# Loads and work moved across the stage borders of a trunk layer: projections, attention, routing

## What was changed

The first attention unit's buffers, the constants of attention, and lambda's vectors are allocated before the projections, most of them as parts of buffers that hold other data only later. The projections' SyncE loads them when it reaches segment 4 of 6, after waiting for the stores of the segments that they are read from. Lambda's stage is gone, and its operations are done within attention. The attention's exponentials, its second unit's queries and keys, and its ring of past keys lie in the space of w_out and w_q; the loads of these weights are issued at the end of attention, w_out after the last prompt weights are transposed, w_q after the last past scores. Attention no longer waits for the last sample outputs to be stored; routing waits where it reads or overwrites them. In routing the loads for row tile 0 come first, and the first sample's scores, exponentials and values follow row tile 0's product with w_out.

```diff
 def project(nc, io, sems, ident, bank, ahead):
...
+                if c == AHEAD_AT:
+                    load_inputs_ahead(sp, io, *ahead)
+                    for slot in range(3):
+                        sp.wait_ge(h_stored[slot], stores(V, V[0] + 1, 0, slot))
+                        sp.wait_ge(qkT_stored[slot], stores(QK, V[0] + 1, 0, slot))
+                    load_made_ahead(sp, io, *ahead)
...
+def load_inputs_ahead(sp, io, space, loaded):
+    sp.dma_start(space["pages"][:, :], io["page_table"]).then_inc(loaded["pages"], 16)
+    sp.dma_start(space["lams"][:, :, :, :].rearrange("p a b d -> p (a b) d"),
+                 io["lams"].partition_broadcast(P)).then_inc(loaded["lams"], 16)
...
+    sp.dma_start(space["strip"][:, 0, :], io["strips"][0, :, :]).then_inc(loaded["unit"], 16)
+def load_made_ahead(sp, io, space, loaded):
+    sp.dma_start(space["q"][:, :], io["qkT"][0, :, 0:SEQ]).then_inc(loaded["unit"], 16)
+    sp.dma_start(space["k"][:, :], io["qkT"][4, :, 0:SEQ]).then_inc(loaded["unit"], 16)
+    sp.dma_start(space["v"][:, :, :], io["va"][0:SEQ, 0:P].rearrange("(j p) e -> p j e", p=P)).then_inc(loaded["unit"], 16)
...
 def attend_both(nc, io, sems, ident, bank, neg_lam, ahead, weights, past_o, handed):
+        in_w_out, in_w_q = (t[:, :, :].rearrange("p k d -> p (k d)") for t in weights)
+        q = [first["q"], in_w_out[:, 0:SEQ]]
+        k = [first["k"], in_w_out[:, SEQ:2 * SEQ]]
+        v = [first["v"], sb("v1", [P, QT, P])]
+        e = in_w_out[:, 2 * SEQ:8 * SEQ].rearrange("p (r m s) -> p r m s", r=3, m=2)
+        kbuf = [in_w_q[:, r * 4 * SEG:(r + 1) * 4 * SEG].rearrange("p (j h t) -> p j h t", j=4, h=4) for r in range(R)]
...
-            load_unit(0)
...
+            sp.wait_ge(wT_in_psum, group_before[N])
+            sp.dma_start(weights[0][:, :, :], io["w_out"].rearrange("(k p) c -> p k c", p=P)).then_inc(handed["w_out_loaded"], 16)
+            sp.wait_ge(scored, CHUNKS)
+            sp.dma_start(weights[1][:, :, :], io["w_q"].rearrange("(k p) c -> p k c", p=P)).then_inc(handed["w_q_loaded"], 16)
...
+            sp.wait_ge(past_o_ready, DB)
+            sp.dma_start(io["mix"][NT - DQ:NT, 0:SEG], os_[:, :]).then_inc(handed["last_past_o_stored"], 16)
...
-            store(DB - 1)
-            pool.wait_ge(past_o_stored, 16 * DB)
...
 # VectorE in attention: lambda's products and sums, then the first scores, then the rest of lambda
+            dve.wait_ge(lams_loaded, 16)
+            nc.vector.tensor_tensor(prod[:, :, :], lams[:, :, 0, :], lams[:, :, 1, :], ALU.mult).then_inc(lam_step, 1)
...
+            for n in range(2):
+                bias_scores(n, 0)
+                bias_scores(n, 1)
+            dve.wait_ge(lam_exps_ready, 1)
+            nc.vector.tensor_tensor(diff[:, :], lam_exps[:, 1:2], lam_exps[:, 0:1], ALU.subtract).then_inc(lam_step, 1)
...
 def sample_and_route(nc, io, sems, ident, bank, weights, chosen, picksT, past_o, handed):
+            sp.dma_start(x_rows[:, :], io["x"][T * P:T * P + P, :]).then_inc(x_loaded, 16)
             load_k(0)
+            sp.dma_start(qs[:, :, :], io["qkT"][8:12, :, SEQ:NT].rearrange("h p t -> p h t")).then_inc(new_loaded, 16)
+            sp.dma_start(kn[:, :, :], io["qkT"][12:16, :, SEQ:NT].rearrange("h p t -> p h t")).then_inc(new_loaded, 16)
...
 # TensorE, front(n): after the product with w_out
-                if n < DB:
+                if n == 0:
+                    past_scores(0)
+                elif n < DB:
                     past_values(n)
-                if n + 1 < DB:
+                if 0 < n < DB - 1:
                     past_scores(n + 1)
...
+                if n == 0:
+                    transpose_past_exps(0, 0)
+                    transpose_past_exps(0, 1)
+                    past_values(0)
+                    past_scores(1)
...
-            pe.wait_ge(new_loaded, 32)
-            past_scores(0)
-            transpose_past_exps(0, 0)
-            transpose_past_exps(0, 1)
             front(0)
...
 # ScalarE in routing
-            act.wait_ge(m_loaded, 16)
-            act.wait_ge(new_loaded, 32)
-            act.dma_start(w_out[:, :, :], io["w_out"].rearrange("(k p) c -> p k c", p=P)).then_inc(w_out_loaded, 16)
-            act.dma_start(w_q[:, :, :], io["w_q"].rearrange("(k p) c -> p k c", p=P)).then_inc(w_q_loaded, 16)
             act.dma_start(sub_keys[:, :, :, :], io["sub_keys"]).then_inc(sub_keys_loaded, 16)
...
 # VectorE in routing
+            norm_mixed(0)
             past_blocks()
-            norm_mixed(0)
-            bias_past(0)
             add_residual(0)
             invert_norm(0)
+            bias_past(0)
...
         phase(project, ident, bank)
-        phase(lambda_column, neg_lam)
-        phase(attend_both, ident, bank, neg_lam)
```

More of the change, by code:

```diff
@@ L82, in _, with project @@
             sp.wait_ge(pad_zeroed, 16)
-def project(nc, io, sems, ident, bank):
+AHEAD_AT = 4
+def project(nc, io, sems, ident, bank, ahead):
     with ExitStack() as ctx:
@@ L410 @@
 UNITS = 4
[L413 to L449, removed]
@@ new lines, in first_unit, with sb, sem @@
+def first_unit(ctx, nc, chosen, y_tok_space, sub_keys):
+    def sb(name, shape, dt=F32):
+        return ctx.enter_context(nc.sbuf_tensor(f"{name}_ps", shape, dt))
+    def sem(name):
+        return nc.alloc_semaphore(name=f"{name}_ps")
+    expert, pick_gate = chosen[0][:, :, :].rearrange("p q k -> p (q k)").bitcast(F32), chosen[1][:, :, :].rearrange("p q k -> p (q k)")
+    keys = sub_keys[:, :, :, :].rearrange("p h c n -> p (h c n)")
+    space = {"q": y_tok_space[:, 0:SEQ], "k": y_tok_space[:, SEQ:2 * SEQ], "v": sb("v0", [P, SEQ // P, P]),
+             "strip": keys.rearrange("p (m c) -> p m c", m=2), "pages": sb("pages", [1, DB * PAGES], I32),
+             "qs": pick_gate[:, 0:4 * NS].rearrange("p (h t) -> p h t", h=4),
+             "lams": pick_gate[:, 4 * NS:4 * NS + 4 * HD].rearrange("p (a b d) -> p a b d", a=2, b=2),
+             "kn": expert[:, 0:4 * NS].rearrange("p (h t) -> p h t", h=4),
+             "second": expert[:, 4 * NS:4 * NS + 1],
+             "sel": expert[:, 4 * NS + 1:4 * NS + 1 + 4 * DQ].rearrange("p (h q) -> p h q", h=4)}
+    loaded = {"unit": sem("unit_loaded0"), "consts": sem("consts_loaded"), "pages": sem("pages_loaded"), "lams": sem("lams_loaded")}
+    return space, loaded
@@ new lines, in load_inputs_ahead @@
+def load_inputs_ahead(sp, io, space, loaded):
+    sp.dma_start(space["pages"][:, :], io["page_table"]).then_inc(loaded["pages"], 16)
+    sp.dma_start(space["lams"][:, :, :, :].rearrange("p a b d -> p (a b) d"),
+                 io["lams"].partition_broadcast(P)).then_inc(loaded["lams"], 16)
+    sp.dma_start(space["second"][:, :], io["second_map"]).then_inc(loaded["consts"], 16)
+    sp.dma_start(space["sel"][:, :, :], io["sel_a"]).then_inc(loaded["consts"], 16)
+    sp.dma_start(space["strip"][:, 0, :], io["strips"][0, :, :]).then_inc(loaded["unit"], 16)
@@ new lines, in load_made_ahead @@
+def load_made_ahead(sp, io, space, loaded):
+    sp.dma_start(space["q"][:, :], io["qkT"][0, :, 0:SEQ]).then_inc(loaded["unit"], 16)
+    sp.dma_start(space["k"][:, :], io["qkT"][4, :, 0:SEQ]).then_inc(loaded["unit"], 16)
+    sp.dma_start(space["v"][:, :, :], io["va"][0:SEQ, 0:P].rearrange("(j p) e -> p j e", p=P)).then_inc(loaded["unit"], 16)
+    sp.dma_start(space["qs"][:, :, :], io["qkT"][0:4, :, SEQ:NT].rearrange("h p t -> p h t")).then_inc(loaded["consts"], 16)
+    sp.dma_start(space["kn"][:, :, :], io["qkT"][4:8, :, SEQ:NT].rearrange("h p t -> p h t")).then_inc(loaded["consts"], 16)
@@ L452, with attend_both @@
 PR = P // 4
 C_A = PAGES // 4
-def attend_both(nc, io, sems, ident, bank, neg_lam):
+def attend_both(nc, io, sems, ident, bank, neg_lam, ahead, weights, past_o, handed):
     with ExitStack() as ctx:
@@ L491, in attend_both @@
             rden_steps.append(rden_steps[-1] + (3 if is_a(n) else 1))
[L493 to L497, removed]
+        first, first_loaded = ahead
+        in_w_out, in_w_q = (t[:, :, :].rearrange("p k d -> p (k d)") for t in weights)
+        q = [first["q"], in_w_out[:, 0:SEQ]]
+        k = [first["k"], in_w_out[:, SEQ:2 * SEQ]]
+        v = [first["v"], sb("v1", [P, QT, P])]
+        strip = [first["strip"], sb("strip1", [P, 2, SEQ])]
+        lams, prod = first["lams"], sb("lam_prod", [P, 2, HD])
+        dots, lam_exps, diff = sb("lam_dots", [P, 2]), sb("lam_exps", [P, 2]), sb("lam_diff", [P, 1])
+        e = in_w_out[:, 2 * SEQ:8 * SEQ].rearrange("p (r m s) -> p r m s", r=3, m=2)
         wT = sb("weights_T", [P, 2, QT, P])
@@ L504, in attend_both @@
         gate = sb("gate", [P, 2 * N + CHUNKS + DB])
-        kbuf = [sb(f"keys{r}", [P, 4, 4, P]) for r in range(R)]
+        kbuf = [in_w_q[:, r * 4 * SEG:(r + 1) * 4 * SEG].rearrange("p (j h t) -> p j h t", j=4, h=4) for r in range(R)]
         vbuf = [sb(f"values{r}", [P, 4, SEG]) for r in range(R)]
@@ L512, in attend_both @@
         v_new = sb("v_new", [DQ, SEG])
-        qs = sb("q_new", [P, 4, NS])
```

(98 more changed lines are left out.)

## The computation

```python
def diff_attn_prompt(qa, ka, va, lam):       # mixer A, 4 heads, 8 row tiles of 128
    ...
        w = diff_weights(diff_scores(qi, k, d, d >= 0), lam)   # softmax(map 1) - lam * softmax(map 2)
        return jnp.einsum('bhqk,bkhe->bqhe', w, v)
def diff_attn_sample(qa, ka, va, cache_k, cache_v, page_table, lam):   # 8 samples x 4 tokens
    kp = cache_k[page_table]                 # 32 pages of 128 keys each, gathered
    ...
def reference(...):
    lam = exp(sum(lambda_q1 * lambda_k1)) - exp(sum(lambda_q2 * lambda_k2)) + lam_init
    qa, ka, va, qb, kb, vb = project(hp, norm1_g, w_in, ...)
    oa = diff_attn_prompt(qa, ka, va, lam)
    ob = dilated_prompt(qb, kb, vb)
    hp = x + concat(rms_norm(oa) * (1 - lam_init), ob) @ w_out
    x2 = rms_norm(hp)
    q = x2 @ w_q                              # then scores with sub_keys, top 16 of 128, twice,
    s = einsum('thcd,hcnd->thcn', q, sub_keys)  # top 16 of the 256 sums, gates by softmax
    hp = hp + sum over the chosen experts of gate * gelu(x2 . u[expert]) * v[expert]
    # the same for the 32 sample tokens, with the dilated window state of mixer B (state_b_k, state_b_v)
```

## Baseline

| | before |
|---|---|
| time, median of 3 | 3398.7 us |
| profiled execution, its own time | 3406.61 us |
| profiled execution, span of the trace | 3404.9 us |
| TensorE matmuls busy | 3049.2 us (90%) |
| VectorE busy | 2648.7 us (78%) |
| ScalarE busy | 1196.1 us (35%) |
| GpSimd busy | 1262.9 us (37%) |
| mean DMA rate | 292 GB/s |

### Profiler output for the unedited kernel

One profiled execution on the slowest core, in us unless ns is written; L12 is line 12 of the kernel. 1 busy time (PEld: TensorE's weight loads), 2 busy tenths in 40 slices (PEclk: granted clock), 3 DMA queues, 4 the chain that ended last, 5 costly groups with the idle time before them and its releaser, 6 DMA issues. The chain is left out here.

```text
span 3404.9 us, 56974 instructions
## 1 busy us (share of the span) xinstructions
PE 3049.2 (90%) x20007; PEld 2554.0 (75%) x20007; DVE 2648.7 (78%) x6155; ACT 1196.1 (35%) x2248; POOL 1262.9 (37%) x1184
## 2 busy tenths in 40 slices
PE   6999689898389884774999999999999999999998
PEld 5788445555266653674889898999999998989897
DVE  6545456453069999995899898989898989989898
ACT  5544244554133332995323131322222222313131
POOL 0000123333000000001465656666565656565654
PEclk9999789999699997998999999999999999999999
DMA  4322689998688846379999999999999999999997
GB/s 155 119 70 74 210 315 371 347 349 276 246 293 296 310 158 223 100 198 322 361 346 345 349 344 353 348 350 355 334 354 340 359 350 345 346 347 344 349 350 265
DMA packets 397790, 992.98 MB, mean 292 GB/s; under 512 B 37057, under 2 KB 163906, under 8 KB 394242
## 3 DMA queue, kind: packets, MB, share of 16 engines
q0 software_dynamic: 147040, 595.54, 48.1%
q1 hardware_dynamic: 248178, 383.51, 32.5%
q10 hardware_dynamic: 2368, 11.54, 0.9%
HBM read 911.55 MB, written 146.41 MB: 311 GB/s over the span
## 5 line engine op out<-in xcount | busy, mean ns | idle before, releaser
L2030 PE MATMUL banks<-x_hi,u_hi 128*128 128x320 f32 x2048 | 635.0, 310 | 38.6 <-ACT gelu L2162 29.4
L2030 PE MATMUL banks<-x_hi,u_lo 128*128 128x320 f32 x2048 | 634.7, 310 | 0.0
L2030 PE MATMUL banks<-x_lo,u_hi 128*128 128x320 f32 x2048 | 634.7, 310 | 0.0
L1991 POOL DMA_INDIRECT uv_row<-in_v_rows,expert_tok x384 | 493.3, 1285 | 352.2 <-DVE y_tok_space L2222 244.1
L1991 POOL DMA_INDIRECT uv_row<-in_u_rows,expert_tok x384 | 500.6, 1304 | 319.3 <-DVE dots L2196 219.4
L2222 DVE SCALAR_TENSOR_TENSOR y_tok_space<-uv_row,share,y_tok_space 128x1024 f32<-128x1024 f32 x415 | 532.8, 1284 | 2.9 <-DMA uv_row<-in_v_rows,expert_tok 0.7
L2196 DVE CUSTOM_DVE_ANT_0 uv_row<-uv_row,x_tok 128x1024 f32<-128x1024 f32 x416 | 507.4, 1223 | 0.3 <-issue 0.3
L2047 PE MATMUL banks<-v_hi,coef_hi 128*128 128x512 f32 x1280 | 499.1, 390 | 5.1 <-issue 5.1
L2047 PE MATMUL banks<-v_lo,coef_hi 128*128 128x512 f32 x1280 | 498.9, 390 | 0.0
L2047 PE MATMUL banks<-v_hi,coef_lo 128*128 128x512 f32 x1280 | 498.4, 389 | 0.0
L2030 PEld LDWEIGHTS banks<-x_hi,u_hi 128*128 128x128 f32 x2048 | 386.4, 189 | 40.2 <-issue 29.6
(11 more groups left out here) (263 smaller groups left out, 5123.3 us busy)
## 6 DMA issues: line engine op xcount, KB each, us to landing
keys_ps<-in_cache_k SPq DMA_DIRECT2D x256, 256.0 KB, 6.8
values_ps<-in_cache_v POOLq DMA_DIRECT2D x256, 256.0 KB, 6.1
uv_raw<-in_u SPq DMA_DIRECT2D x128, 512.0 KB, 6.8
uv_raw<-in_v SPq DMA_DIRECT2D x128, 512.0 KB, 6.7
scratch_gates<-stage SPq DMA_DIRECT2D x10, 4096.0 KB, 30.1
gates<-scratch_gates SPq DMA_DIRECT2D x128, 320.0 KB, 6.0
out_win_k_out<-in_state_k POOLq DMA_DIRECT2D x8, 4088.0 KB, 14.4
out_win_v_out<-in_state_v POOLq DMA_DIRECT2D x8, 4088.0 KB, 26.7
```

What stands on the lines that cost most here:

```text
L1991: pool.indirect_dma_start(out=rows[n % ROWS][:, :], out_offset=None, in_=io["u_rows" if kind == "u" else "v_rows"], in_offset=bass.Indirec ...
L2030: ins = nc.tensor.matmul(bank[:, c, 0:CH], u[r][a][:, k * P:(k + 1) * P], x2[b][:, k, c * CH:(c + 1) * CH], start=(k == 0 and a == b), sto ...
```

## Expected

The prediction took two stage borders to be serial chains of stage end, transfers and first products, with no engine usefully working. Gains of 18 and 27 us (33 + 7 - 5 - 8) total 45, giving 3354 us, range 3340 to 3370.

## Measured

The kernel now needs 0.87% less time.

The changed kernel takes 3372.15 us (median of four runs, 3371.18 to 3375.56); the kernel before took 3401.61 us beside it (four runs, 3398.31 to 3405.39). The ratio is 0.9913, 95% interval 0.9901 to 0.9926: 29.5 us faster by the medians, where 3354 us was predicted.

A forecast was written before the change was run, and what follows sets the result against it.

The forecast's parts named there:

- the two borders: Into attention and from attention to routing, where no engine has useful work: 18 us and 27 us to be gained.
- the first border: Lambda's stage into attention: first bias at 368 to 369 us instead of 387.27, 18 to 19 us gained, whole stage shifting.
- the weights in the attention's tail: End of attention: about 24 us of free transfer time, roughly what 8 MB needs; 5 us charged for delayed value pages.
- the end of the stage: End of attention: the output's store no longer ends the stage, 7 us back.
- routing's first product: Start of routing: some 8 us to the first product with w_out instead of 41, 33 us gained.
- the price of the new order: Routing's row tile 0: past scores, exponentials, values and the wait for second keys between its steps cost about 8 us.
- The feared way: Weights starve value pages for 24 us, DMA-bound state copies and key loads swallow both shifts: 3407 us; slower given 0.02.

## Looking back

### Why the prediction had the two borders right and their sum wrong: 45 us forecast, 29.5 measured

**The measured outcome and its cause.** The kernel went from 3401.6 to 3372.2 us because waiting at two stage borders was taken away; the engines' busy times did not change. Four parts were undone, each alone. With the first unit and lambda's vectors loaded at the attention's start again the kernel took 17.6 us more, which makes this the largest part; with the attention's last store back on GpSimd and waited for, 9.9 us more; with both weights loaded in routing again, 7.5 us more; with routing's old order, 3.9 us more, and this last is hardly clear of the spread of the runs. These add up to 38.9 us and not to 29.5, so the parts lean on one another; which ones do was not tried.

**Right: the first border.** The forecast took the first bias from 387.3 to 368 or 369 us and said that the attention shifts as a whole. It came at 368.7, and with the loads put back at the attention's start it came at 385.6 and the kernel took 3389.8 us: 16.9 us there, 17.6 at the end. A small step was left out: the layout of the sample's queries now stands between the first scores and the first weights, whose lead was 15.0 us, and the lead was 16.5 us in the last sample, not 18.5.

**Wrong in size: the weights in the attention's tail.** The forecast counted 24 us of free transfer time, from DMA shares of 0.66 and 0.12 between 840 and 880 us of the old trace, held that to be about what 8 MB needs, and charged 5 us. The tail lost 9.5 us: the lead fell from 16.5 to 7.0 us while PE waited 13.3 us for value pages, against 4.7 in the old kernel. The step that failed is the count of free time. Of those 24 us, 17.6 lay between 860 and 880 us, and half of that stretch was the end of the stage that the same change cuts away. In the place that was left, 815 to 853 us, the DMA engines were busy 0.59 of the time without weights: 15.6 us free, and 8.4 MB at the 390 GB/s seen there need 21.5. With both weights taken out of the tail the attention took 484.3 us from its first bias to its last copy instead of 493.4, 9.1 us less; the shortfall of 5.9 us that the count gives is smaller, and the difference stays open. With either weight alone in the tail it cost nothing, within 1 us: one fits into the 15.6 us, two don't. The value pages come by GpSimd's queue and the weights by SyncE's: a page took a median of 3.7 us to land with no weight in flight and 9.4 with two. The Trainium skill, "DMA: Bandwidth & Descriptors", section "Queues, rings and completion order", says that each DMA engine takes turns between the queues that have work for it, a packet at a time; by that rule, a bulk load on another queue slows pages that something waits for, and these two figures agree.

**Right in kind, a little low: the end of the stage.** The forecast gave 7 us back for no longer ending the stage with the output's store; the traces show 8.2, and with that store alone put back on GpSimd, with its wait, the kernel took 3382.1 us, 9.9 more. The data are not what takes the time: the 8 KB landed after 1.8 us, while the next stage's first load came 9.9 us after the issue. The Trainium skill, "DMA: Bandwidth & Descriptors", section "Anatomy of one DMA — SWDGE (gpsimd) path", puts the fixed cost of such a transfer near 2 us; the 1.8 us agree, so some 8 us are something else at this border.

**Wrong in size, and in what it was waiting for: routing's first product.** The forecast put the first product with w_out 8 us after the stage's first load, where it had been 41; it came after 13.9. So 27 us were gained here and not 33, the largest single miss. The weights were there in time (the second had landed by 854.7 us, before the stage began), and the wait was for small things: the gains (the norm's scale factors, 4 KB) landed 7.8 us after the first load was issued, beside 1 MB of sub-keys, and then came a chain of squares, table load, root, reciprocal, scaling, transposes and copy, 6.1 us. The forecast gave its 8 us without terms; the 6.1 us of the chain leave 1.9 of them for the loads, and the gains alone took 3.0 to land at their quickest. The sub-keys' share shows where their load was held until the mixed rows were in: with w_q alone loaded in routing, the gains landed 3.0 us after their issue instead of 6.3, and the first product came 11.6 us after the first load.

The forecast also took the old 41 us for the time of the transfers alone. In the old trace they ended otherwise: ScalarE issued w_out, w_q and the sub-keys there, and the issue of the sub-keys, behind 8 MB on its own queue, took 23.1 us (886.31 to 909.43). The squares that head the chain to the first product are ScalarE's too and started at 909.54; w_out had landed by 913.9, and the product started at 920.56, 6.6 us later. With both weights issued by ScalarE in routing again, that issue took 18.6 us; with one weight before it 1.8 or 1.7, with none 0.35. So the change frees ScalarE as well as moving the bytes. How much each is worth was not tried; in the old trace w_out's own landing leaves at most those 6.6 us to ScalarE's hold-up and to the first sample's steps, which then stood in the same chain.

**Right: the price of the new order.** Between the first w_out and the first w_q product 32.6 us passed instead of 23.8, so the first sample's scores, exponentials and values, which now follow row tile 0's product with w_out, cost that tile 8.7 us; 8 was said. Putting the old order back moved the first w_out product 13.4 us later and the kernel by only 3.9, since these steps must stand somewhere.

**The sum.** 18.6 - 2.1 - 9.5 + 8.2 + 26.9 - 8.7 + 0.5 = 33.9 us in the two traces, where 18.5 - 5 + 7 + 33 - 8, 45 us rounded, was forecast: 11.6 us short, 6.1 of them at routing's first product, 4.5 in the tail and 2 behind the first border, while the other terms give 1 us back. The medians lie only 29.5 us apart, mainly since the profiled run of before (3406.6 us) was above its own median by 5 us; in which terms of the sum these 5 us sit is not known. The forecast of 3354 us was set from a median of 3398.7 us for the kernel before, which with one more run became 3401.6, and this makes the remaining 3 of the 18 us between 3354 and 3372. The feared way, in which transfer-bound stages swallow both shifts, did not happen: from the first w_q product on the lead stayed within 1 us of 33.5 until the end.

### What to carry to other kernels

Free transfer time is to be counted where the loads will stand once the change is made, not in idle time that the change itself removes; here a load beside pages that an engine waits for cost nothing until the sum no longer fitted. Bring early only what the first product needs: with w_out in the tail and w_q at routing's start the kernel took 3364.5 us, 7.6 less than with both in the tail. There w_q landed 24.6 us after its issue and was first used 45 us after it. Part of the 7.6 us may come from the sub-keys, whose load then also started later. At a stage border price the whole chain from the first small load to the first product, vector and scalar steps included; look at which engine issues the last store and who waits for it, and do not issue large loads from the engine that heads the chain, as ScalarE did here for 23.1 us.

### What the runs showed of the hardware that was not expected

The end of a stage behind a store that GpSimd issued and waited for took 9.9 us from the issue, with the DMA engines idle for about 8 of them; behind the same 8 KB issued by SyncE and not waited for it took 1.65 us (862.87 to 864.52). Which of the two, issuer or wait, makes the difference was not tried. At the end of the projections a 256 KB store that SyncE issued and waited for let the next stage start 3.2 us after the issue (361.63 to 364.87), so a wait alone does not cost as much.

A transfer's issue can hold an engine for long: ScalarE's issue of the 1 MB of sub-keys took 23.1 and 18.6 us behind two 4 MB loads on its own queue, 1.8 and 1.7 us behind one, and 0.35 us behind none.

The cost of extra traffic had a threshold: 4 MB in the attention's tail cost 0 to 0.5 us, 8 MB cost 9.1.
